# Splitting the weights of the third block's head projections between ScalarE and GpSimd

### What is the reference?

```python
h = rmsnorm_3(x, norm1_w) * (1 + sc1) + sh1
pq, pff, pfb, pi, pg, ... = split_proj(h @ w_in)          # each 512 x 1024
k_f, lg_f = hgrn2_gates(heads(pff), lb_fwd)               # sigmoid(-f), log(clip(sigmoid(f)))
k_b, lg_b = hgrn2_gates(heads(pfb), lb_bwd)
o_f, _ = gla_chunked(q, k_f, i, lg_f, s_fwd)              # per head, chunkwise recurrence
o_b, _ = gla_chunked(flip(q), flip(k_b), flip(i), flip(lg_b), s_bwd)
o = rmsnorm_3(o_f + flip(o_b), gn_w) * silu(heads(pg))
```

### What does the change do?

The 32 tiles of the head projections get a split number like the others. ScalarE writes their high halves (`high`), six before the loop and one in every other step of it; GpSimd, told by `by_act`, subtracts to make the low halves; TensorE makes three passes with the halves of `hn`, which exist already. `hn` itself is no longer read there.

```diff
-            to_split(T0, H0 - T0)
+            to_split(T0, END - T0)
...
                 halve_tiles(pool, T0, H0 - T0)
+                halve_tiles(pool, H0, 32, range(H0, END))
...
                     if half == 0:
-                        pe.wait_ge(w_in[t % RING], 16 * (t // RING + 1))
+                        pe.wait_ge(w_split, split_no[t] + 1)
                         bank_take(pe, b)
+                    w_hi, w_lo = parts_of(t)
                     for k in range(4 * half, 4 * half + 4):
-                        last = nc.tensor.matmul(psum[:, b], slot(t % RING)[:, k], hn[:, k], start=(k == 0),
-                                                stop=(k == KT - 1))
+                        last = three(psum[:, b], w_hi[:, k], w_lo[:, k], n_hi[k], n_lo[k], k == 0, k == KT - 1)
...
+                def high(j):
+                    t = H0 + j
+                    act.wait_ge(w_in[t % RING], 16 * (t // RING + 1))
+                    act.wait_ge(w_used, split_tiles[split_no[t] - NHI] + 1)
+                    nc.scalar.activation(hi_part(t), ring[:, t % RING * 1024:(t % RING + 1) * 1024], ACT.Copy)
+                    act.drain().then_inc(w_hi_in, 1)
...
+                for j in range(3):
+                    high(j)
                 gates(0, "f")
+                high(3)
                 gates(0, "b")
+                high(4)
                 logs(0)
                 query(0)
+                high(5)
                 gate_silu(0)
...
                         if i in (6, 7):
                             copy_far(s - 1)
+                        if i % 2 == 0 and 4 * hd + 6 + i // 2 < 32:
+                            high(4 * hd + 6 + i // 2)
                         if hd + 1 < KT:
                             if i == 4:
                                 gates(hd + 1, "f")
```

### What did one profiled run look like?

One profiled execution on the slowest core, in us unless ns is written; L12 is line 12 of the kernel. 1 busy time (PEld: TensorE's weight loads), 2 busy tenths in 40 slices (PEclk: granted clock), 3 DMA queues, 4 the chain that ended last, 5 costly groups with the idle time before them and its releaser, 6 DMA issues. The chain is left out here.

```text
span 3921.8 us, 42849 instructions
## 1 busy us (share of the span) xinstructions
PE 3634.8 (93%) x16156; PEld 2772.8 (71%) x16156; DVE 1623.2 (41%) x2766; ACT 1046.0 (27%) x1855; POOL 1525.1 (39%) x876
## 2 busy tenths in 40 slices
PE   9999999999986899999999998959799989799998
PEld 7887977777744797777745886837555578577886
DVE  4822023223323004444322104332477878757741
ACT  2102123222213103333522001133566620122110
POOL 6764632333112503333203664615100136365664
PEclk9999999999988859999999998979899989899999
DMA  4222211111133201111144321212111112122321
GB/s 151 97 96 76 96 58 45 49 49 49 54 118 81 76 6 53 55 54 60 57 154 142 114 93 60 96 37 96 59 49 49 49 60 97 54 91 82 98 95 59
DMA packets 82206, 295.78 MB, mean 75 GB/s; under 512 B 9201, under 2 KB 9457, under 8 KB 81874
## 3 DMA queue, kind: packets, MB, share of 16 engines
q1 hardware_dynamic: 80208, 285.85, 22.3%
q0 software_dynamic: 1504, 5.63, 0.7%
q10 hardware_dynamic: 290, 1.58, 0.1%
HBM read 290.92 MB, written 2.10 MB: 75 GB/s over the span
## 5 line engine op out<-in xcount | busy, mean ns | idle before, releaser
L584 POOL TENSOR_SCALAR arena_r<-ring 128x1024 fp32r<-128x1024 f32 x430 | 461.9, 1074 | 2206.6 <-PE psum L596 1441.2
L594 PE MATMUL psum<-arena_r,arena_r 128*128 128x512 f32 (+2 forms) x3120 | 1242.9, 398 | 53.9 <-POOLq L587 25.0
L595 PE MATMUL psum<-arena_r,arena_r 128*128 128x512 f32 (+2 forms) x3120 | 1210.5, 388 | 0.0
L596 PE MATMUL psum<-arena_r,ring_r 128*128 128x512 f32 (+1 forms) x3088 | 1198.7, 388 | 0.0
L586 POOL TENSOR_TENSOR ring_r<-ring,arena_r 128x1024 fp32r<-128x1024 f32 x430 | 1050.5, 2443 | 82.8 <-issue 26.1
L594 PEld LDWEIGHTS psum<-arena_r,arena_r 128*128 128x128 f32 x3120 | 598.1, 192 | 194.9 <-POOLq L587 36.4
L595 PEld LDWEIGHTS psum<-arena_r,arena_r 128*128 128x128 f32 x3120 | 598.7, 192 | 121.9 <-issue 9.2
L596 PEld LDWEIGHTS psum<-arena_r,ring_r 128*128 128x128 f32 x3088 | 586.7, 190 | 120.2
L1092 DVE SCALAR_TENSOR_TENSOR arena<-arena,con,psum 128x512 f32<-128x512 f32 x64 | 47.8, 747 | 558.3 <-PE psum L1038 558.3
L2181 PE MATMUL psum<-arena,ring 128*128 128x512 f32 x512 | 234.6, 604 | 14.5 <-ACT arena L2240 14.5
L2181 PEld LDWEIGHTS psum<-arena,ring 128*128 128x128 f32 x512 | 95.3, 194 | 117.1 <-issue 117.1
(11 more groups left out here) (368 smaller groups left out, 4426.1 us busy)
## 6 DMA issues: line engine op xcount, KB each, us to landing
ring<-in_weights SPq DMA_DIRECT2D x534, 512.0 KB, 3.3
arena<-in_x_t SPq DMA_DIRECT2D x8, 256.0 KB, 6.2
arena<-in_w_ck POOLq DMA_DIRECT2D x2, 1024.0 KB, 10.9
arena<-in_w_cv POOLq DMA_DIRECT2D x2, 1024.0 KB, 18.9
out_t<-arena SPq DMA_DIRECT2D x8, 256.0 KB, 2.2
arena<-in_ln_bc ACTq DMA_DIRECT2D x1, 1024.0 KB
arena<-in_ctx_t POOLq DMA_DIRECT2D x1, 1024.0 KB, 6.1
arena<-in_w_s ACTq DMA_DIRECT2D x1, 512.0 KB
```

What stands on the lines that cost most here:

```text
L584: nc.gpsimd.tensor_scalar(hi_part(t), src, 1.0, 1.0, ALU.mult, ALU.mult)
L594: nc.tensor.matmul(out, w_hi, a_hi, start=start, stop=False)
L595: nc.tensor.matmul(out, w_hi, a_lo, start=False, stop=False)
L596: return nc.tensor.matmul(out, w_lo, a_hi, start=False, stop=stop)
```

### What were the times without the change?

| | before |
|---|---|
| time, median of 3 runs | 3921.06 us (3919.69 to 3925.12) |
| the profiled execution's own time, and its span | 3923.53 us, 3921.8 us |
| busy over the span: PE, DVE, ACT, POOL | 93%, 41%, 27%, 39% |
| head projections (L2181), first to last start of a matmul | 2794.9 to 3129.7 us |
| two heads, 2870 to 2955 us: time from one head's first scores to the next's | 42.55 us |
| 2870 to 2912 us: busy PE, DVE, ACT, POOL | 40.27, 33.88, 28.78, 0.00 us |
| the same stretch: granted TensorE clock | 1.00 |
| last head, 3130 to 3168 us: busy PE, DVE; clock | 25.96, 32.19 us; 0.78 |

### Did it help?

Run time went up by 0.58%.

| | before | after |
|---|---|---|
| time, median | 3922.61 us (3919.69 to 3925.12, 4 runs) | 3945.40 us (3943.28 to 3947.28, 4 runs) |
| the profiled execution's own time, and its span | 3923.53 us, 3921.8 us | 3943.28 us, 3941.5 us |
| busy over the span: PE, DVE, ACT, POOL | 93%, 41%, 27%, 39% | 92%, 42%, 27%, 41% |
| first scores of head 0 (first matmul) | 2827.16 us | 2819.68 us |
| three heads in the middle of the loop | 127.45 us, 42.5 us per head | 138.05 us, 46.0 us per head |

The ratio of after to before is 1.0058, 95% interval 1.0041 to 1.0076: the kernel became 23 us slower. Up to the loop it gained: head 0's first scores start 7.5 us earlier. Of these, 3.4 us lie ahead of the changed stretch (TensorE's last matmuls before the projections started at 2790.45 us instead of 2793.89), 4 us in it.

The account below looks back on a forecast made before the run. TensorE sets the pace, but VectorE's chain was taken as the next limit, about 41 us per head: 10.5 us saved over seven heads plus 3 us net in head 0, about 13 us in all, giving 3908 us, range 3893 to 3917.

Parts of the forecast that it names:

- GpSimd was idle here: Head loop: GpSimd had free time, its low halves coming two tiles ahead of TensorE; no cost was put on them.
- The three passes: Head projections: a half projection falls from 3.42 to 2.8 us, 5 us less TensorE work per head.
- ScalarE's copy ahead of the gates: Head loop: a 1024-column high half, 1.06 us and a drain, lengthens VectorE's clip wait from 1.45 to about 2.6 us.
- About 41 us per head: VectorE's chain in the head loop: 42.55 - 4.5 + 0.4 + 2.6 us, saving 1.5 us per head.
- the wait for TensorE's products before the states: VectorE's wait per head before the states, 1.8 us: its part on TensorE should mostly vanish, leaving least gaps.
- Head 0: First head: starts some 2 us later as ScalarE copies first, its eight halves shorten by 5 us, 3 us net.
- The strongest way to the other side: Head loop: TensorE's clock falls and copies delay exponentials; two more us per head give 3935 us; slower overall had 0.07.

### Why was the prediction wrong?

The main cause: the GpSimd subtractions that make the low halves hold VectorE, which carries the chain of each head. A VectorE operation with both inputs in SBUF stands still while GpSimd subtracts two SBUF tiles; the two multiplications of `decayed_keys` (a head's keys with their decays) and the one of a head's output took 3.50 and 2.60 us instead of 1.29 and 0.69. In three heads VectorE was busy for 118.48 us instead of 102.58 with the same operations. Without the 32 subtractions, with the same copies and as many matmuls (the low part of these weights is left out), the kernel took 3921.51 us instead of 3945.40; with 32 such subtractions added to the kernel before, and nothing else, it took 3962.51 us instead of 3923.19.

Point by point:

- **"GpSimd was idle here, and its low halves run two tiles ahead."** This is the step that failed. The prediction asked whether GpSimd's results come in time, and priced its work at nothing because the engine was idle. Its work is paid by VectorE, about 1.3 us per subtraction, four to a head. Of the 5.2 us per head, 2.8 reach the time, since VectorE waits less elsewhere. The sum lacks this term, +24 us.
- **The three passes: 5 us less TensorE work per head, of which little stays.** Right. The passes alone, with neither copies nor subtractions, gave 41.1 us per head instead of 42.5, and 3910.17 us, 13 us below before. TensorE then stands 3.7 us per head until ScalarE's gates free an accumulator bank, and then does half of the next half projection at the clock's lower level (0.50, that of 1.2 GHz).
- **ScalarE's copy ahead of the gates would lengthen the clip's wait (VectorE's clip needs both gates) from 1.45 to 2.6 us.** Right in kind, too small. Without subtractions the wait was 3.3 us; with that one copy moved behind the logarithms the kernel took 3915.94 us, 6 us less. All copies together cost 11 us (3921.51 against 3910.17).
- **About 41 us per head with passes and copies.** By chance this is what the passes reach alone. With the copies too, without subtractions, it was 43.2 us. Two terms of VectorE's chain were too small, by the 2 us that are missing: the clip's wait by 0.7 us, and the wait for TensorE's products before the states, of which the sum left only the least gap, while 1.5 of its 1.8 us stayed. So passes and copies cancelled, 0.9996 of before, where 13 us of gain were forecast.
- **Head 0: a start 2 us later, 5 us shorter.** Right in size. From its first projection to its first scores it went from 32.3 to 26.8 us. The first projection began 2.46 us, instead of 0.96, after the start of TensorE's last matmuls ahead of it, so 1.5 us later. But the wait was for GpSimd's first low half (1.33 us) and not for ScalarE: with the copies and without subtractions the gap was 0.88 us. Net, 4 us against the 3 forecast.
- **The strongest way to the other side: lower clock and delayed exponentials, 3935 us.** The clock did fall (0.89 over three heads, 1.00 before), and the copies did cost, but without the subtractions these two leave the kernel level with before. The hold was not among the ways named.

Added one after the other, the three parts are worth -13 us (passes), +11 (copies) and +24 (subtractions). They are differences of neighbouring runs, so that they add up to the change's +22 is no check of them, and the split depends on the order: added alone to the kernel before, the subtractions cost 39 us. The Trainium skill has the hold in "SBUF — State Buffer", section "Who interferes with whom"; the 2.60 us row shows it here. That page read ahead would have raised the term. So would the trace of before, where the one head beside which GpSimd split three tiles took 47.7 us instead of 42.5.

With each subtraction cut into eight pieces VectorE's excess fell to about half, yet the kernel took 3942.62 us, only 3 us less. Of the 2.3 us per head by which VectorE was less busy, the clip's wait for the gates took 1.9 back. Open: which of the copies cause the half of their cost that the moved copy didn't return, and why the subtractions alone cost more than beside passes and copies.

### What carries over to other kernels?

Idle time of GpSimd is no free room beside a VectorE that works from SBUF on the critical chain: ask for each VectorE operation there whether its inputs are in SBUF (with both of them there it was held where it met a subtraction, and the clip with its single one was held too), and price the hold at up to a whole GpSimd instruction. Before adding work to a side engine, look at whom its results release and also at whom its running stops: a count of the same operations with more busy time is the sign. And a faster TensorE is worth what the next wait in the same step leaves; here 5 us of TensorE work per head, by the spacing of its records, became 1.4 us of time.

### What did the runs show of the hardware?

- A VectorE `tensor_tensor` from SBUF was held to the end of a 128x1024 GpSimd subtraction (2.60 us instead of 0.69), a pick with data from PSUM was not (0.75 us). The clip, a `tensor_scalar` of 1024 columns from one SBUF tile, was held as well (1.34 us instead of 0.69, in the trace of before). Operations already under way made GpSimd wait: 2.85 to 2.88 us instead of 2.34.
- Cut into eight pieces, the subtraction and VectorE alternated: 256-column operations at 0.67 to 0.69 us instead of 0.42, and 4.84 us for the eight pieces instead of 2.34 to 2.88 for the whole. Before the loop, with hardly any VectorE work beside them, the eight pieces took 3.4 us.
- After TensorE had stood for 3.78 us (with the passes alone) the granted clock was 0.50, and a three-pass block took 1.41 us instead of 0.69; two of the four blocks of a half projection ran at that level. After 5.26 us it was three of four, and the half projection took 4.7 us.
